# Discarded TensorE products of zeros at the start of an eight-core decoder-layer kernel

**Trace summary.** The page is one execution under the profiler, slowest core; times in us unless marked ns, Lnnn a source line. Parts: engine busy times, 40 slices in busy tenths (PEclk is TensorE's granted clock), DMA queues, the critical chain, the costliest instruction groups (busy, mean ns, idle before and its releaser), DMA issues.

```text
span 768.7 us, 15203 instructions; the slowest of 8 cores (763.4 to 768.7 us)
## 1 busy us (share of the span) xinstructions
PE 710.5 (92%) x5290; PEld 379.3 (49%) x5370; DVE 367.9 (48%) x829; ACT 377.3 (49%) x552; POOL 151.9 (20%) x165
## 2 busy tenths in 40 slices
PE   4799999998898999999999889999999999999995
PEld 2354444445564555565656555654444444444442
DVE  3666454322564556564656664766422222222444
ACT  2446545355654666676766666763222222223433
POOL 1100000105520101010100110001323332321663
PEclk9999999998998999999999999999999999999998
DMA  8978973810000110011100101002852222200796
GB/s 194 236 198 194 244 178 73 132 32 2 2 2 29 29 17 14 2 15 15 30 1 3 29 2 28 3 2 56 135 126 41 42 42 42 41 1 1 233 306 232
DMA packets 39684, 57.68 MB, mean 75 GB/s; under 512 B 23825, under 2 KB 24209, under 8 KB 39346
## 3 DMA queue, kind: packets, MB, share of 16 engines
q1 hardware_dynamic: 31682, 39.58, 18.6%
q0 software_dynamic: 7776, 16.78, 14.2%
q10 hardware_dynamic: 144, 0.26, 0.1%
HBM read 59.76 MB, written 8.39 MB: 89 GB/s over the span
## 4 chain that ended last, share of the span: by engine, by line
PE 81%; DVE 9%; issue 6%; ACT 3%; DMA 1%; DVEq 0%; SPq 0%; ACTq 0%
PE psum L1438 14%; PE psum L826 12%; PE psum L728 11%; PE psum L1164 10%; PE psum L714 8%; PE psum L1491 7%; PE psum L1445 7%; PE psum L1104 6%; PE psum L861 3%; ACT arena L1133 3%; DVE arena L1204 1%; DVE arena L1209 1%; DVE arena L1001 1%; PE psum L691 1%; DMA arena<-gpre 1%
## 5 line engine op out<-in xcount | busy, mean ns | idle before, releaser
L1133 ACT ACTIVATE arena<-psum 128x1024 bf16<-128x1024 f32 (+3 forms) x259 | 218.9, 902 | 110.8 <-PE psum L1104 107.3
L1164 PE MATMUL psum<-arena 128*128 128x130 bf16 x1780 | 134.4, 223 | 5.2 <-DVE arena L1209 2.3
L1164 PEld LDWEIGHTS psum<-arena 128*128 128x128 bf16 x1780 | 105.7, 99 | 54.3 <-issue 47.5
L826 PE MATMUL psum<-arena 128*128 128x512 bf16 x469 | 116.4, 384 | 13.3 <-ACT arena L1133 5.9
L1438 PE MATMUL psum<-arena 128*128 128x512 bf16 x504 | 115.2, 379 | 0.4
L1450 ACT ACTIVATE arena<-psum,arena 128x512 f32<-128x512 f32 x64 | 44.0, 687 | 120.4 <-PE psum L1438 120.4
L1454 DVE SCALAR_TENSOR_TENSOR arena<-arena,psum 128x512 f32<-128x512 f32 x64 | 43.9, 687 | 117.4 <-PE psum L1445 117.4
L728 PE MATMUL psum<-arena 128*128 128x512 bf16 x375 | 87.2, 379 | 0.4
L1438 PEld LDWEIGHTS psum<-arena 128*128 128x128 bf16 x512 | 50.1, 98 | 60.2
L1104 PE MATMUL psum<-arena 64*128 64x512 bf16 (+3 forms) x568 | 73.2, 338 | 6.9 <-ACT arena L1133 4.3
L826 PEld LDWEIGHTS psum<-arena 128*128 128x128 bf16 x512 | 47.3, 99 | 58.2 <-issue 14.8
(11 more groups left out here) (101 smaller groups left out, 620.7 us busy)
## 6 DMA issues: line engine op xcount, KB each, us to landing
arena<-x_perm SPq DMA_DIRECT2D x48, 512.0 KB, 6.1
arena<-w_chunk POOLq DMA_DIRECT2D x40, 256.0 KB, 5.3
out_own<-arena SPq DMA_DIRECT2D x15, 512.0 KB, 4.7
arena<-w_y POOLq DMA_DIRECT2D x8, 256.0 KB, 6.2
arena<-wo_r POOLq DMA_DIRECT2D x1, 2048.0 KB, 21.1
arena<-w_wide POOLq DMA_DIRECT2D x4, 256.0 KB, 10.8
arena<-w_wide POOLq DMA_DIRECT2D x1, 1024.0 KB, 11.6
arena<-gpost SPq DMA_DIRECT2D x1, 512.0 KB, 3.8
```

The source lines that it names most:

```text
L826: p.op("pe", (lambda e: e.matmul(bank(bk), lhsT=lhs(kc), rhs=rhs(kc), start=(kc == 0), stop=(kc == n - 1))), reads=rd, writes=[("bank", bk)])
L1133: p.op("act", (lambda e, a0=a0, a1=a1, c0=c0, c1=c1, bias=bias: e.activation(out=PT[sl][:, a0:a1, c0 * 128:c1 * 128], in_=psum[:, a0:a1, c ...
L1164: p.op("pe", (lambda e, kd=kd, m=m, cb=cb, acc=acc, first=first, vj=vj: e.matmul(acc, lhsT=PT[sl][:, 2 * kd + m, cb * 128:(cb + 1) * 128], ...
```

**Starting point.**

- time, median of three: 770.78 us
- the profiled execution's own time: 770.28 us
- its span on the slowest core (core 4): 768.7 us
- PE busy: 710.5 us (92%)
- DVE busy: 367.9 us (48%)
- ACT busy: 377.3 us (49%)
- chain that ended last: PE 81%, DVE 9%, issue 6%, ACT 3%, DMA 1%

**Reference program.**

```python
h = rms_norm(x, g_pre)                       # x: (4, 4096, 1024)
proj = h @ w_in                              # (4, 4096, 6144)
q, k, v, z_a, cb, cc, cx, z_c, ga, gc = jnp.split(proj, idx, axis=-1)
o = diff_attention(q, k, v, lam, slopes)     # causal, 4 heads, two softmax maps each
o = rms_norm(o, subln_gain) * (1.0 - lam_init)
y_attn = (o.reshape(B, S, 512) * silu(z_a)) @ w_attn_o
u = causal_depthwise_conv(cc * cx, conv_w)
y_conv = ((cb * u) * silu(z_c)) @ w_conv_o
y = sigmoid(ga + b_a) * y_attn + sigmoid(gc + b_c) * y_conv
out = x + rms_norm(y @ w_out, g_post)
```

**Modification.** A helper `spin` writes products of zeros (128x128 by 128x512, bf16) to PSUM bank 5, which nothing reads. The zeros are a memset of the first 512 columns of the last `xn` buffer, which block 3 is the first to use. Nine such products stand before the norm row, six behind it, four behind the transposes of blocks 0, 1 and 2, and six within the first value product, two each behind its second, fourth and sixth part. All other operations stay as they are.

```diff
             x_load(0)
             ld("sp", identb, identb_d, ("identb",), "ldib")
+            p.op("dve", lambda e: e.memset(xn[NXN - 1][:, 0:512], 0.0), writes=[("xn", NXN - 1)])
+
+            def spin(times):
+
+                for _ in range(times):
+                    p.op("pe", lambda e: e.matmul(bank(5), lhsT=xn[NXN - 1][:, 0:128], rhs=xn[NXN - 1][:, 0:512], start=True, stop=True),
+                         reads=[("xn", NXN - 1)], writes=[("bank", 5)])
+
+            spin(9)
             grow = reg(kt_off, 4 * K, F32)
...
                      reads=[("att",), ("grow",)], writes=[("bank", 6 + half)])
                 p.op("dve", (lambda e, half=half: e.tensor_copy(out=gpre[:, half * 512:(half + 1) * 512], in_=bank(6 + half))),
                      reads=[("bank", 6 + half)], writes=[("gpre",)])
+            spin(6)
             x_load(2, (wvd[0],))
...
                     p.op("pe", (lambda e, kc=kc: e.matmul(bank(bk), lhsT=h_blk(n, kc), rhs=wv[kc // 2][:, kc % 2, :], start=(kc == 0),
                                                           stop=(kc == KC - 1))),
                          reads=[hname(n), ("wv", kc // 2)], writes=[("bank", bk)])
+                    if n == 0 and kc in (1, 3, 5):
+                        spin(2)
...
             norm_of(0)
             transpose_of(0)
+            spin(4)
             evict_of(0)
             norm_of(1)
             EARLY = 10
...
                 if n < EARLY:
                     vproj(n)
                     transpose_of(n + 1)
+                    if n < 2:
+                        spin(4)
                     evict_of(n + 1)
```

**Outcome.** The edit hardly moved the run time (-0.45%).

The kernel with the added products takes 766.72 us (median of seven runs, three of the kernel before having given 770.78 us ahead of the prediction). The ratio to the kernel before is 0.9955, with a 95% interval of 0.9939 to 0.9971: 0.45% faster. Now and then a run of either kernel comes out far slower (815.34 us before, 835.95 us after with the clock of one die at 0.86 to 0.89); such runs are left out of every ratio and every mean here. The profiled execution took 766.77 us, its slowest core is now core 0 with 765.2 us. Three lines of the profile page after: the span, the busy times and the chain that ended last.

A forecast was written before the change was run, and what follows sets the result against it. The start was taken as one chain (gain row, normalisation, transposes, copy, value product), the slowest core setting the time. Core 4: 768.7 - 2.1 = 766.6 us; 770.78 less about 3 us gave 767.7 us, range 764.8 to 770.6.

The forecast's parts named there:

- That TensorE runs at half rate until it has worked for a while, and that cores differ in when: Start: core 4's first two value products take 3.57 and 3.54 us, later ones 1.89; fifth starts at 30.55 to 34.61 us.
- That every core would be fast by the first value product: Start: added products fill TensorE's rests, so the first value product needs 3.1 us instead of 3.57.
- That the second value product, and on core 6 the third, is where the start gains its time: Second value product 1.65 us shorter on core 4, transposes about 0.4; gains 2.1 us on core 4, some 4.5 on core 6.
- That the end of the first value product would hardly move: First value product: faster TensorE hardly moves its end, as the last weights come only at 17.87 us on core 6.
- That cores 4 and 2 would stay the slowest, because the granted clock falls most there in the attention stage: At 200 to 240 us: clock 0.90 against 0.96 on core 3, expected to stay; core 4 gives 768.7 - 2.1 = 766.6 us.
- The way to no gain, that TensorE stays slow through the added products: Start: products behind three transposes cost 2.3 us, those within the first value product 2.6; about 774 us; slower given 0.06.

**Why the prediction was right.**

Predicted were 767.7 us (764.8 to 770.6) and a gain of 0.4%; measured were 766.72 us and a ratio of 0.9955 (0.9939 to 0.9971). The main cause of the gain is that TensorE reaches its full rate earlier, by the second value product on six cores and within it on the other two, because products of zeros keep it at work in its rests from the first transposes on. Before, the second value product (eight products of 512 columns) took 3.3 to 3.6 us on four of eight cores and 1.9 us on the others; after, it takes 1.9 us on six cores and 2.2 to 2.4 us on two. With only the products behind the transposes and within the first value product the time was 0.9969 of before (0.9955 to 0.9983). With all 33 products in place but 2 columns wide, 0.999 (0.9976 to 1.0005): the same instructions with and without work differ by 2.5 us on the slowest core, of the 3.3 us between the mean runs before and after. That the time came out within 1 us of the forecast is in part luck, since the forecast had it on another core and by another sum.

**That TensorE runs at half rate until it has worked for a while, and that cores differ in when: right.** The Trainium skill says the same in "TensorE: Matmul & The Clock Gate", Part 1 (The HAM clock gate): the throttled state is the default, activity releases it, and the number of slow products varies from run to run. The trace agrees on a start at half rate and shows a like spread between the cores: in the kernel before, the fifth value product starts between 30.1 and 34.6 us. That every core would be fast by the first value product came true too: a pair of its products that stands by itself took 0.59 to 0.72 us after the change, where core 6 before took 1.01 us.

**That the second value product, and on core 6 the third, is where the start gains its time: right.** Core 4 was to gain 2.1 us at the start and gained 2.5 (fifth value product 32.15 to 29.62 us), core 6 was to gain 4.5 and gained 2.7 (34.61 to 31.93 us), since the last pair of its first value product, which waits for weights, came at 19.29 us and not at 17.87. The mean of the eight cores gained 1.0 us. But one profile of each is a small sample. Taking three profiles in which the products do no work (the kernel before, the one with 2 columns, the one with the memset alone: 24 cores) against two with all of them at work (16 cores), the first attention product starts at 156.8 us against 155.2, 1.6 us earlier, and the mean span is 765.7 against 763.2 us, 2.4 us shorter. By these the start is the larger part, and the other 0.8 us lie in the attention stage; in the two profiles of before and after alone the start gained 1.0 us and the attention stage 1.4 us.

**That the end of the first value product would hardly move: right.** It ends at 18.45 us before and at 18.39 us after, on the mean of the cores: on five cores before and on all eight after it waits for weights, the last of which land at 17 to 19 us in both kernels. So the faster norm row, which the prediction did not count on (3.75 us before, 1.95 to 2.08 us on four cores after), is worth nothing by itself. With only the 15 products around the norm row the kernel was slower than before, 1.002 (1.0006 to 1.0035), though 0.42 us of its lag at the fifth value product comes from a late VectorE.

**That cores 4 and 2 would stay the slowest, because the granted clock falls most there in the attention stage: this step failed.** The prediction took a fall that one profile showed for a trait of these cores: 768.7 - 2.1 = 766.6 us. Over 180 to 260 us core 4 had a mean granted clock of 0.89 before and of 0.98 after, and in the profile of the kernel before with nothing but the memset of the zeros added again 0.89. Over 34 timed runs of the kernel before, core 4 took 762.7 to 769.8 us and was the slowest in 6 of them, core 2 in 8 and core 3, one of the two early ones, in 4. After the change core 4 took 758.9 to 761.6 us in all six runs, so a core can keep a lead through a series; why it did isn't known. The fall isn't set by when attention starts either: after the change cores 1, 2, 4 and 5 all start it at 154.1 to 154.4 us, and their clocks there are 0.91, 0.94, 0.98 and 0.91.

Where the clock falls is regular. On every core TensorE rests in the attention stage for over 1 us at the same places, near 183, 200, 208 and 232 us, and in all eight profiles every fall of the granted clock between 175 and 260 us, to 0.50, begins within 3 us of one of them. What differs by core and run is at how many of them it falls and for how long; no run shows what decides that. Core 4 before fell three times. Timeline of its TensorE at the rests, and the table by stage of what follows them:

```profile
184.18 0.62 PE L910 MATMUL psum<-arena 128*128 128x2 bf16 x16 [2.28 <-DVE arena L965]
...
210.72 0.39 PE L1164 MATMUL psum<-arena 128*128 128x130 bf16 x4 [1.07 <-DVE arena L1204]
...
235.90 1.04 PE L1104 MATMUL psum<-arena 64*128 64x512 bf16 x4 [1.96 <-DVE arena L1024]
...
184.00:191.00 7.00, 6.61 (x47) 3.74 (x48) 0.19 (x1) 1.94 (x2) 2.46 (x3) 0.51 0.00 0
...
211.00:215.00 4.00, 3.79 (x39) 3.61 (x38) 3.79 (x6) 0.69 (x1) 4.00 (x4) 0.57 0.00 0
...
235.00:242.00 7.00, 5.04 (x29) 3.09 (x31) 2.23 (x7) 1.94 (x2) 0.08 (x1) 0.52 0.18 75
```

Core 4 after rests at the same places (1.36, 1.17, 1.07 and 1.61 us) and fell at the last alone. What such falls cost is regular too. The attention stage, by the mean granted clock over 180 to 260 us:

| granted clock, 180 to 260 us | 0.98 | 0.96 | 0.94 | 0.91 | 0.89 |
|---|---|---|---|---|---|
| attention stage before, us | | 378.0 to 378.2 | 378.9 to 379.2 | | 381.8 to 382.0 |
| attention stage after, us | 374.7 | 377.6 | 377.3 to 378.5 | 379.3 to 379.8 | |
| with the memset alone, us | | 376.6 to 376.9 | 377.9 | | 380.4 to 380.9 |

From column to column the stage takes 0.4 to 1.5 us more, and 2.9 us between 0.98 and 0.96 (one core each); and of eight cores the slowest counts. Before, two cores had the lowest level; after, none. The mean level is close, 0.931 before and 0.936 after, and no run shows that the products change it.

The rows of the table also differ at the same clock: after the change the stage takes 0.4 us less at 0.96 and 1.1 us less at 0.94. All changed kernels lack two pauses of VectorE, 0.46 us each, that stand on the chain at about 409 and 489 us in the kernel before. The old kernel with nothing but the memset of the zeros added lacks them too, and took 1.000 of the time (0.9984 to 1.0016); but it has a pause of 0.42 us at the start in their place, which the full change has not, and its interval is too wide to rule out a gain of 0.1%. So the 3.5 us of the measured ratio are, for the greater part, the work of the added products at the start (2.5 us on the slowest core, by the kernel with 2 columns); the rest, about 1 us, is not told apart between the two pauses, the falls of the clock and chance.

**The way to no gain, that TensorE stays slow through the added products: it came about in part.** After the change four cores (0, 1, 5 and 6) run the norm row at 3.78 us and the first transposes in 1.06 us, and reach the full rate only at about 14 us, behind 12 us of unbroken work. The prediction put about 774 us on the case that all cores stay slow; its own two costs, 2.3 and 2.6 us, add up to 775.7. Timeline of TensorE on core 0 after the change:

```profile
1.88 4.00 PE L563 MATMUL psum<-arena 128*128 128x512 bf16 x9 [1.88 <-DVE arena L573]
5.81 3.78 PE L582 MATMUL psum<-arena 1*128 1x512 f32 x4
9.52 2.74 PE L563 MATMUL psum<-arena 128*128 128x512 bf16 x6
12.05 1.06 PE L701 MATMUL psum<-arena 128*128 128x128 bf16 x8
12.90 1.78 PE L563 MATMUL psum<-arena 128*128 128x512 bf16 x4
14.52 0.60 PE L724 MATMUL psum<-arena 128*128 128x512 bf16 x2
```

It costs nothing there, since the first value product waits for its last weights all the same (by 0.18 to 1.02 us on these four cores) and only the second one's rate counts.

**What the prediction left out: full rate that comes early can be lost at the wait for weights.** On cores 3 and 7 after the change TensorE waits for the last weights for 1.78 and 1.23 us and then does transposes and zero products at half rate. Timeline of TensorE on core 3 after the change, and a row of its table by stage:

```profile
17.90 0.59 PE L724 MATMUL psum<-arena 128*128 128x512 bf16 x2 [1.78 <-DMA arena<-w_wide]
18.33 1.00 PE L701 MATMUL psum<-arena 128*128 128x128 bf16 x8
19.13 1.91 PE L563 MATMUL psum<-arena 128*128 128x512 bf16 x4
20.83 2.37 PE L724 MATMUL psum<-arena 128*128 128x512 bf16 x8
...
18.00:22.00 4.00, 4.00 (x18) 1.96 (x17) 2.74 (x4) 2.58 (x5) 1.07 (x2) 0.57 0.92 244
```

The granted clock is 0.57 there, the four added products behind the transposes take 1.91 us and not 1.03, and the second value product starts at 20.83 us, 1.5 us behind core 4's, 0.7 us of it because its last weights came later. The Trainium skill describes such a fall in "TensorE: Matmul & The Clock Gate", HAM oscillation: a wait for a transfer slows the engine again. By this 0.57 the trace agrees that it happens. The waits of the page's example last 3 to 5 us, though, and here one of 1.78 us was enough, while core 4 kept the full rate through two of 1.22 and 1.23 us. Both late cores start the fifth value product at 31.61 and 31.83 us, where the four late cores before did at 31.65 to 34.61 us.

**What to carry to other kernels.**

Where TensorE starts in short pieces with rests between them, look at what one product of the same shape takes on every core, not on the slowest alone: here 0.43 against 0.22 us, with the switch between 18 and 30 us by core. Filler products paid here where they filled the rests right ahead of the first stretch that waits for no transfer (0.9969 by themselves); far ahead of it they were worth nothing (1.002 for the head alone). To learn what a filler's work is worth, compare with the same instructions made short, because an added instruction can shift pauses elsewhere. A core's lag in one profile need not be its property: where the granted clock falls on some cores and not on others, compare means over cores and stages cut at fixed instructions.

**What the runs showed of the hardware that was not expected.**

- The granted clock of the tables stands at 1.00 from the start of the span while products take 0.43 us; in the kernel before it does so on every core from 0 to 40 us. The trace has no record of the clock ahead of its first rise, and the tables put 1.00 there. The first record is the rise: at 18.6 to 29.9 us by core before (23.6 us on core 4, where the transposes at 23.58 us take 0.62 us and not 1.06), and after the change at 4.7 to 6.0 us on four cores and at 13.6 to 14.4 us on the others. A fall that comes later does show, such as the 0.57 on core 3.
- In the attention stage the granted clock falls to 0.50 only near rests of TensorE of 1.06 to 2.29 us, at one to three places per core; the same rest brings a fall on one core and none on another.
- Eleven microseconds of unbroken work (nine products of zeros, the one-row f32 products, six products of zeros, eight transposes) did not bring four cores to full rate, while the other four were there during the norm row.
- VectorE has pauses of 0.46 us between two instructions, at the same instruction on all eight cores of a kernel. An added memset moves them (from about 409 and 489 us to the fifth value product of the start, 0.42 us); moving a small memset to GpSimd in exchange did not put them back. They stand at one place of each 64 records of VectorE, waits counted (numbers 59, 443, 571, 827, 955, 1083 and 1211 in eight kernels). What happens there is open.
